# Second expert's first gate/up tiles fetched before the block table, rows split behind the router logits

### What is the reference?

```python
def _moe(x, w_router, b_router, w_gate_up, b_gate_up, w_down, b_down):
    logits = (xt @ w_router).astype(jnp.float32) + b_router.astype(jnp.float32)
    top_v, top_e = lax.top_k(logits, TOP_K)
    gate_w = jax.nn.softmax(top_v, axis=-1)
    ...                                   # tokens sorted by expert, in blocks
    def expert_block(args):
        xb, e = args
        gu = xb @ w_gate_up[e] + b_gate_up[e]
        g, u = jnp.split(gu, 2, axis=-1)
        g = jnp.minimum(g, SWIGLU_LIMIT)
        u = jnp.clip(u, -SWIGLU_LIMIT, SWIGLU_LIMIT)
        hid = (u + 1.0) * g * jax.nn.sigmoid(SWIGLU_ALPHA * g)
        return hid @ w_down[e] + b_down[e]
    ...                                   # weighted sum of each token's 4 experts
```

### Which lines change?

SyncE issues the fetch of the second expert's gate/up tiles 0 to 2 into the landing places right behind the first expert's last gate/up tiles, ahead of its wait for the block table. The second expert's other transfers (gate/up tiles 3 to 7, down tiles) stay behind that wait. GpSimd no longer waits for the table ahead of the split, only behind it, and its copying loop starts at the second expert instead of the third; the counts of `stage_in` are moved by one to fit.

```diff
@@ sync engine
             load_gate_up(4, 5, 6, 7)
             sp.wait_ge(x1_ready, 3)
             load_gate_up(0, 1)
+            for k in range(STAGED):
+                sp.dma_start(staged[:, k, :], gu_k[1, :, k, :]).then_inc(stage_in[k], 16)
             sp.wait_ge(table_ready, 1)
...
-            load_expert(1, 0)
+            load_expert(1, STAGED)
             with sp.Fori(2, E) as e:
                 for k in range(STAGED):
                     sp.wait_ge(gu_in[k], e * 16)
@@ gpsimd engine
             iota(block_iota, [[1, ENTRIES]]).then_inc(consts_made, 1)
             pool.wait_ge(lg_ready, 2)
-            pool.wait_ge(table_ready, 1)
             step(pool.memset(work[0:PACKED, 5 * AW:5 * AW + HALF], 0.0))
...
             step(pool.memset(sums_room, 0.0))
             pool.sem_inc(sum_added, 8)
 
-            with pool.Fori(2, E) as e:
+            pool.wait_ge(table_ready, 1)
+            with pool.Fori(1, E) as e:
                 last = pool.value_load(last_block[0:1, bass.ds(e - 1, 1)], min_val=0, max_val=MAX_BLOCKS - 1)
                 for k in range(STAGED):
-                    pool.wait_ge(stage_in[k], e * 16 + (STAGE_IN - 16))
+                    pool.wait_ge(stage_in[k], e * 16 + STAGE_IN)
                     pool.wait_ge(gu_used, last * KC + (k + 1))
                     pool.tensor_copy(gate_up_w[:, k, :], staged[:, k, :]).then_inc(gu_in[k], 16)
```

### What does the profiler show before the change?

One profiled execution on the slowest core, in us unless ns is written; L12 is line 12 of the kernel. 1 busy time (PEld: TensorE's weight loads), 2 busy tenths in 40 slices (PEclk: granted clock), 3 DMA queues, 4 the chain that ended last, 5 costly groups with the idle time before them and its releaser, 6 DMA issues.

```text
span 1317.4 us, 20558 instructions
## 1 busy us (share of the span) xinstructions
PE 1040.4 (79%) x7346; PEld 410.9 (31%) x7347; DVE 560.9 (43%) x962; ACT 228.1 (17%) x504; POOL 323.5 (25%) x227
## 2 busy tenths in 40 slices
PE   7998899978995899855456659976778985869956
PEld 5776464434231333211112113221212321222313
DVE  1699786437432445621112123522414451234325
ACT  1212452222111111200000111110111110101112
POOL 2576732105411110112221111111112112221110
PEclk9999789988997999977777779977979997979978
DMA  9986999998899949699999999899999989999993
GB/s 360 405 307 253 351 359 353 383 384 347 332 422 422 422 180 378 274 422 422 422 422 422 422 422 422 335 420 422 422 422 422 407 322 422 421 422 422 422 422 145
DMA packets 72405, 499.14 MB, mean 379 GB/s; under 512 B 7357, under 2 KB 7930, under 8 KB 19034
## 3 DMA queue, kind: packets, MB, share of 16 engines
q1 hardware_dynamic: 66336, 429.88, 79.6%
q0 software_dynamic: 4688, 67.26, 12.7%
q10 hardware_dynamic: 1354, 1.65, 0.3%
HBM read 496.06 MB, written 2.71 MB: 379 GB/s over the span
## 4 chain that ended last, share of the span: by engine, by line
DMA 41%; PE 38%; DVE 8%; issue 5%; POOL 4%; SPq 3%; ACT 1%; POOLq 0%; DVEq 0%; ACTq 0%
DMA pages_a<-in_w_gate_up 29%; PE bank L964 12%; PE bank L1013 10%; DMA down_w<-in_w_down 7%; POOL gate_up_w L1541 3%; DVE down_w L1599 2%; PE bank L752 2%; DMA gate_up_w<-in_w_gate_up 2%; PE bank L832 1%; SPq L530 1%; PE bank L1025 1%; PE bank L990 1%; PE bank L599 1%; DMA pages_a<-in_cache_k,page_row 1%; DVE pages_b L1593 1%
## 5 line engine op out<-in xcount | busy, mean ns | idle before, releaser
L964 PE MATMUL bank<-gate_up_w,pages_b 128*32 128x512 f32 x3264 | 445.3, 653 | 213.9 <-POOL gate_up_w L1541 207.3
L1541 POOL COPY gate_up_w<-pages_a 128x2048 f32<-128x2048 f32 x90 | 171.6, 1912 | 764.3 <-DMA pages_a<-in_w_gate_up 631.6
L1953 DVE TENSOR_TENSOR pages_b<-bank,work 32x512 f32<-32x512 f32 x100 | 68.4, 684 | 472.5 <-ACT work L1313 470.8
L964 PEld LDWEIGHTS bank<-gate_up_w,pages_b 128*32 128x32 f32 x3264 | 89.6, 113 | 454.8 <-POOL gate_up_w L1541 284.1
L1013 PE MATMUL bank<-down_w,pages_b 128*32 128x512 f32 x1632 | 188.0, 593 | 13.3 <-DMA down_w<-in_w_down 13.2
L1313 ACT ACTIVATE work<-bank 32x512 f32<-32x512 f32 x100 | 58.9, 589 | 226.3 <-PE bank L1013 225.0
L1013 PEld LDWEIGHTS bank<-down_w,pages_b 128*32 128x32 f32 x1632 | 50.8, 110 | 144.6 <-issue 111.6
L1307 ACT ACTIVATE pages_b<-bank 128x256 f32<-128x256 f32 x51 | 19.6, 384 | 377.9 <-PE bank L990 377.9
L1978 DVE TENSOR_SCALAR pages_b<-bank 128x256 f32<-128x256 f32 x51 | 21.6, 424 | 139.4 <-PE bank L964 139.4
L599 PE MATMUL bank<-x_cols,gate_up_w 128*128 128x264 f32 x256 | 61.4, 402 | 0.6 <-ACT x_cols L1148 0.6
L599 PEld LDWEIGHTS bank<-x_cols,gate_up_w 128*128 128x128 f32 x256 | 50.1, 198 | 13.3 <-issue 2.3
(11 more groups left out here) (369 smaller groups left out, 1089.5 us busy)
## 6 DMA issues: line engine op xcount, KB each, us to landing
gate_up_w<-in_w_gate_up SPq DMA_DIRECT2D x166, 1024.0 KB, 17.4
down_w<-in_w_down SPq DMA_DIRECT2D x128, 1024.0 KB, 10.7
pages_a<-in_w_gate_up SPq DMA_DIRECT2D x90, 1024.0 KB, 16.6
gate_up_w<-in_w_in SPq DMA_DIRECT2D x4, 2048.0 KB, 19.1
gate_up_w<-in_w_out SPq DMA_DIRECT2D x1, 4096.0 KB, 23.9
pages_a<-in_w_in SPq DMA_DIRECT2D x1, 2048.0 KB, 25.7
pages_a<-in_w_mem_kv SPq DMA_DIRECT2D x1, 2048.0 KB, 27.9
down_w<-in_cache_mem_v SPq DMA_DIRECT2D x1, 2048.0 KB, 12.3
```

What stands on the lines that cost most here:

```text
L964: last = pe.matmul(p_gu[side][g * SLOTS:(g + 1) * SLOTS, :], xg_t[:, k % 4, k // 4, side * SLOTS:(side + 1) * SLOTS], gate_up_w[:, k, :].r ...
L1541: pool.tensor_copy(gate_up_w[:, k, :], staged[:, k, :]).then_inc(gu_in[k], 16)
L1953: dve.tensor_tensor(quad_rows[block * SLOTS:(block + 1) * SLOTS, h * HALF:(h + 1) * HALF], bank[1][h * PAIR:h * PAIR + SLOTS, :], down_par ...
```

### What were the times without the change?

| | |
|---|---|
| time, median of 3 | 1321.47 us (1321.21 to 1324.27) |
| the profiled execution's own time | 1319.1 us |
| its span | 1317.4 us |
| busy: PE, DVE, ACT, POOL | 79%, 43%, 17%, 25% |
| HBM read | 496.06 MB, 379 GB/s over the span |
| DMA rate in most slices after 340 us | 420 to 422 GB/s |
| chain that ended last | DMA 41%, PE 38%, DVE 8% |
| GpSimd's split with its memsets | 308.75 to 338.82 us |

### What did the forecast say?

From 340 us on the weight stream, 12 MB per expert at full DMA rate, was taken as the bound. DMA about zero; 7.5 less 1.9 less about 1.1 gave +4.5 us: 1326.0 us, range 1319.5 to 1331.5.

### Did it help?

Slower: a run takes 0.52% more time than it did.

The changed kernel takes 1328.11 us (median of 20 runs, 1321.95 to 1340.95) against 1320.07 us for the kernel before (20 runs, 1315.56 to 1324.27). The ratio is 1.0052, 95% interval 1.0034 to 1.0070: slower by about 7 us by the ratio, 8.0 us by the medians.

What follows compares the result with a forecast made beforehand.

Steps and rivals of the forecast that it cites:

- The mechanism: Router logits to block table: the moved split runs beside VectorE's routing chain and slows it; DMA gain about zero; slower 0.50.
- The sum: VectorE's routing chain: 4 x 1.88 = 7.5, less 1.9 already paid, less about 1.1 for overlap, is +4.5 us.
- The early fetch is worth about nothing: Weight stream: 3 MB put into the hole at 305 to 310 us gain about zero.
- the filled hole: Weight stream, 305 to 310 us: filled, it comes back as a longer hole at 330 to 335 us.
- the first hole: Weight stream, 305 to 310 us: it waits for the block table, ready at 308.6 us.
- What the split costs: VectorE's routing chain: about four of six GpSimd subtractions hit it, 1.88 us each, +4.5 us after deductions.
- 1.9 us given back behind the table: VectorE's chain before: one subtraction visibly hit it, so 1.9 us were already paid and come off the 7.5.
- The copies for the second expert come in time: GpSimd: its three copies for the second expert should end before TensorE wants those tiles.
- The strongest way to a faster time: Behind the table: split gone by about 320 us, token spreading at full clock, about 1316 us; faster given 0.14.

### Why was the prediction right?

The forecast was 1326.0 us, 4.5 us slower, in a range of 1319.5 to 1331.5; the kernel measured 1328.11, 7 to 8 us slower. The mechanism held. The sum was too small by a term that it did not have: GpSimd's casts and copies hold VectorE too, for 4.7 us.

**The main cause.** GpSimd's split of the rows now runs beside VectorE's routing chain and holds up its small operations, one after the other. Router logits to block table went from 17.1 to 28.75 us. With the split moved alone, and no early fetch, it was 29.6 us and the kernel as slow as with both (1328.99 us against 1318.95 of before). With both parts but without the split's six subtractions it was 20.6 us and the kernel as fast as before within 2 us (1320.86). The late table delays TensorE's first down product, and with it the second expert's down tiles, by 8.7 us counted from the logits; from there on the weight stream runs at full rate, and the span is 8.8 us longer.

**The early fetch is worth about nothing: right, as far as the runs show.** The step was that the filled hole comes back as a later one, because the down tiles wait for the first down product anyway. The profile shows the fetch at full rate from 305 to 310 us where it had been at 0.08, and idle stretches of 20.4 us in all behind it against 11.8 before. With the split moved in both, the kernels with and without the early fetch took 1328.11 and 1328.99 us, and from the block table to the first down issue 24.98 and 24.90 us. That is no gain within the noise; one of 2 or 3 us is not excluded by the times alone. A detail was missed: the first hole was not closed but moved, to 312 to 321 us, since the next five tiles still wait for the table, which is later.

**What the split costs: right in kind, too small.** The estimate was that four of the split's six subtractions would each hold a VectorE operation for 1.88 us, 7.5 us in all, less 1.1 us of overlap; that is 6.4 us more on the chain to the table, and with 1.9 us given back behind the table +4.5 in sum. Measured were 11.65 us more to the table and 3.3 us given back, in sum +8.3; with 0.35 us lost behind that, the down product comes 8.7 us later.

On the way to the table twelve operations became longer, by 0.3 to 1.95 us, 12.5 us in all. Laid beside GpSimd's rows, six of them met the six subtractions, one each, and lost 7.8 us: a `TENSOR_SCALAR` went from 0.20 to 1.99, a comparison from 2.34 to 4.29. Five met casts and one a copy, and lost 4.7 us: a cast of the table went from 0.18 to 1.06 beside a GpSimd cast. Some 0.8 us of this fell on time in which VectorE had waited for TensorE before. So the 7.5 us for the subtractions came out, but by luck, as six hits of 1.3 us on average and not four of 1.88. The step that failed is the one that let subtractions alone hold VectorE: casts and copies were put at nothing, and they cost 4.7 us. The kernel in which the subtractions alone are left out bears this out, with 20.6 - 17.1 = 3.5 us of the delay still there. The larger relief behind the table, 3.3 us for 1.9, took back part of the miss.

The sign was already in the trace of the kernel before, which has the same operation of VectorE twice, first with GpSimd idle and then beside a cast (start, duration, operation):

```profile
299.54 0.96 DVE L1905 TENSOR_TENSOR work<-small 128x768 f32<-128x768 f32 x1
...
312.97 1.77 DVE L1905 TENSOR_TENSOR work<-small 128x768 f32<-128x768 f32 x1
```

```profile
312.89 1.04 POOL L1527 CAST x_cols<-pages_b 128x1024 bf16<-128x1024 f32 x1
```

The Trainium skill ("SBUF — State Buffer", section "Who interferes with whom") says that VectorE and GpSimd share one pair of SBUF ports under an exclusive lock, that an operation of VectorE with two SBUF inputs contends with a GpSimd instruction that reads SBUF, and that a reduction does not contend. This trace agrees, and the wait lasted as long as the other's instruction: the comparison with two inputs waited from 309.26 to the end of the subtraction at 311.33 us, GpSimd's next cast then took 3.05 us for 1.03 beside the comparison, and the reductions kept their 0.94 and 2.34 us.

**The copies for the second expert come in time: right.** GpSimd made the three copies at 323.4 to 329.2 us, and TensorE wanted these tiles from 337.3 us on. This needed the moved split: with the early fetch alone the copies stood behind the split, the first ended at 338.5 us, the down product was 12.25 us later counted from the logits, and the kernel took 1334.47 us. So the early fetch needs the moved split, and the moved split costs some 8 us while the fetch wins nothing that shows.

**The strongest way to a faster time did not come.** It was that the split, gone by about 320 us, relieves everything behind the table, and that the spreading of the tokens on TensorE then runs at full clock. The relief was there (3.3 us), but the spreading of the tokens, which began behind 1.57 us of idle time of TensorE (2.92 before), ran mostly at half clock as before: granted clock 0.50 (1.2 of 2.4 GHz) from 329 to 341 us, 8.9 us for 36 matmuls that took 10.1 before. The 24 gate/up matmuls behind them fell into the same stretch and took 5.15 us for 3.60, so nothing was won between the clamping and the down product (18.45 us against 18.1).

### What carries over to other kernels?

Ahead of moving work of GpSimd to an "idle" time, look at what VectorE does in that time and whether the next engine waits for it: here 30 us of GpSimd's work, moved about 18 us earlier, held a chain of small operations for 11.65 us. And ahead of filling a hole in a transfer stream, find the event with which the stream starts again behind it: where that event is set by another engine, as TensorE's down product is here, bytes moved early only lengthen the next hole.

### What did the runs show of the hardware?

Work on GpSimd that does no arithmetic holds VectorE as well: in the changed kernel five small operations beside casts lost 0.6 to 0.9 us each, beside the split without its subtractions the table came 3.5 us later, and beside plain copies an operation of 0.96 us took 2.51. A GpSimd operation on 8 partitions takes as long as one on 128 of the same row length, and holds VectorE as long: 2.11 us for the subtraction of 8x1024, 2.14 for that of 128x1024 in the kernel before, and in the changed kernel an operation that starts with the one lost 1.95 us, with the other 1.94. The 8 sample rows are thus about a third of the split's time: 325.73 to 336.5 us of 308.75 to 338.82 before.
